# One bias table stored in eight parts instead of one, and two zero fills left out, in a one-core decoder step

### What does this kernel compute?

```python
(q, kc, vc, ksl, vsl, kw, vw, gts, hc, bc, cc, z), gate = modulate_project(xp, c_prompt, ada_w[l], ada_b[l], norm_g[l], w_in[l])
o_attn = nsa_prompt(q, gts, kc, vc, ksl, vsl, kw, vw, cmpw, rel_bias)
...
def compress(kv, pe, w1, w2):                      # 64 rows of K or V become one
    blocks = kv.reshape(b, l // BLK, BLK, g, d) + pe[None, None, :, None, :]
    flat = blocks.transpose(0, 1, 3, 2, 4).reshape(b, l // BLK, g, BLK * d)
    return jax.nn.silu(flat @ w1) @ w2
...
lg = jnp.einsum('bqghd,bwgd->bghqw', qs, k_win) + tab[t5_bucket(d_win)].transpose(2, 3, 0, 1)
```

### Which lines change?

The bias rows are stored by eight transfers of 384 KB, each with 16 of the 128 copies. They stand at products 1, 3, 5 and 7 of blocks 0 and 1, and each waits until the product before is done. SP's wait for `row_st` counts eight transfers. Both zero fills of `xp4` and the semaphore `xz` are gone, and with it SP's two waits.

```diff
-            sp.wait_ge(xz, 1)
             sp.wait_ge(kc_st, 32)
...
-            sp.wait_ge(xz, 2)
...
-            sp.wait_ge(row_st, 16)
+            sp.wait_ge(row_st, 16 * 8)
...
-            def store_bias():
+            def store_bias(q):
 
                 rv = rows
-                po.dma_start(rowd, bass.AP(rv.tensor, rv.offset, [list(rv.ap[0]), [0, P], [1, XW]])).then_inc(row_st, 16)
+                po.dma_start(rowd[:, 16 * q:16 * q + 16, :], bass.AP(rv.tensor, rv.offset, [list(rv.ap[0]), [0, 16], [1, XW]])).then_inc(row_st, 16)
...
-                    if n == 0 and i == 1:
-                        store_bias()
+                    if n < 2 and i % 2:
+                        po.wait_ge(*made(n, i - 1))
+                        store_bias(4 * n + i // 2)
...
-            po.memset(xp4[1][:, :, :, :], 0.0).then_inc(xz, 1)
...
-                    if n == NBLK - 1 and i == 3:
-                        dve.wait_ge(*made(n, 2))
-                        dve.memset(xp4[0][:, :, :, :], 0.0).then_inc(xz, 1)
```

More of the change, by code:

```diff
@@ L345, in build @@
         op_kept, op_hi = tail_t, tb_mm
-        out_st, xz = sem("out_st"), sem("xz")
+        out_st = sem("out_st")
         nout, prompt_out = [0], []
```

### What did one profiled run look like?

The page is one execution under the profiler, slowest core; times in us unless marked ns, Lnnn a source line. Parts: engine busy times, 40 slices in busy tenths (PEclk is TensorE's granted clock), DMA queues, the critical chain, the costliest instruction groups (busy, mean ns, idle before and its releaser), DMA issues.

```text
span 1500.7 us, 27906 instructions
## 1 busy us (share of the span) xinstructions
PE 1428.8 (95%) x10526; PEld 1232.9 (82%) x10526; DVE 962.7 (64%) x2310; ACT 704.1 (47%) x1546; POOL 235.1 (16%) x441
## 2 busy tenths in 40 slices
PE   4999899999999999989989989989999999999998
PEld 1899899999999999977767777777777766688886
DVE  2646688788787787857776576676566554643226
ACT  2423233332332323255677767777777756621111
POOL 1100020110101101131021232242231141000000
PEclk9999999999999999989999999999999999999999
DMA  9336552333333323596131321121121039963231
GB/s 353 100 113 114 71 149 60 99 92 77 107 79 92 94 57 107 140 329 216 59 105 29 84 70 43 46 83 43 38 57 29 22 113 343 275 199 98 84 88 36
DMA packets 169670, 164.76 MB, mean 110 GB/s; under 512 B 53645, under 2 KB 150029, under 8 KB 164161
## 3 DMA queue, kind: packets, MB, share of 16 engines
q1 hardware_dynamic: 153904, 94.11, 22.9%
q0 software_dynamic: 15632, 68.87, 15.0%
HBM read 131.27 MB, written 35.83 MB: 111 GB/s over the span
## 4 chain that ended last, share of the span: by engine, by line
PE 78%; DVE 9%; DMA 4%; ACT 4%; issue 3%; SPq 2%; DVEq 0%; POOL 0%; ACTq 0%
PE PS L1268 23%; PE PS L1634 12%; PE PS L1440 8%; PE PS L1405 7%; PE PS L1384 5%; PE PS L1320 4%; PE PS L1385 4%; PE PS L1225 2%; PE PS L1226 2%; PE PS L1227 2%; DMA wr<-in_w_in 1%; PE PS L1487 1%; PE PS L1591 1%; SPq L713 1%; PE PS L1431 1%
## 5 line engine op out<-in xcount | busy, mean ns | idle before, releaser
L1268 PE MATMUL PS<-bo,wsl 128*128 128x264 f32 x4104 | 501.4, 285 | 7.8 <-DVE yy L2188 3.8
L1268 PEld LDWEIGHTS PS<-bo,wsl 128*128 128x128 f32 x4104 | 499.8, 188 | 9.6 <-DVE yy L2188 4.3
L1895 ACT ACTIVATE pr<-PS,nm 128x640 f32<-128x640 f32 (+7 forms) x256 | 181.2, 709 | 44.6 <-DVE nm L2400 42.2
L1730 ACT ACTIVATE wsl<-wsum 128x512 fp32r<-128x512 f32 x105 | 65.6, 631 | 238.6 <-DVE wsum L2120 238.6
L1918 ACT ACTIVATE ptt<-PS 128x512 f32<-128x512 f32 x264 | 149.8, 601 | 44.0 <-PE PS L1405 43.7
L1405 PE MATMUL PS<-ident,pr 128*128 128x128 f32 x1056 | 148.1, 275 | 0.0
L1440 PE MATMUL PS<-ptt,kvt 128*64 128x256 f32 x1056 | 137.2, 391 | 0.0
L1405 PEld LDWEIGHTS PS<-ident,pr 128*128 128x128 f32 x1056 | 123.1, 142 | 9.0 <-ACT ptt L1918 0.4
L1440 PEld LDWEIGHTS PS<-ptt,kvt 128*64 128x64 f32 x1056 | 67.0, 137 | 41.4 <-issue 16.7
L2400 DVE CUSTOM_DVE_ANT_0 PS<-PS,near,nm 128x256 f32<-128x256 f32 x192 | 94.7, 493 | 6.8
L2399 DVE TENSOR_REDUCE nm<-PS 128x1 f32<-128x128 f32 (+5 forms) x128 | 70.6, 551 | 40.5 <-PE PS L1385 40.0
(11 more groups left out here) (360 smaller groups left out, 2379.9 us busy)
## 6 DMA issues: line engine op xcount, KB each, us to landing
wr<-in_w_in SPq DMA_DIRECT2D x32, 512.0 KB, 5.7
adaw<-in_ada_w SPq DMA_DIRECT2D x8, 1024.0 KB, 9.5
wr<-in_w_in SPq DMA_DIRECT2D x32, 256.0 KB, 4.6
q_stacked<-qp POOLq DMA_DIRECT2D x64, 128.0 KB
qb<-q_stacked SPq DMA_DIRECT2D x32, 256.0 KB, 3.1
mr<-mixed SPq DMA_DIRECT2D x16, 512.0 KB, 3.8
mixed<-yy POOLq DMA_DIRECT2D x16, 264.0 KB
xb<-in_x_prompt POOLq DMA_DIRECT2D x8, 512.0 KB, 4.5
```

The lines of the kernel that those rows point to most:

```text
L1268: ins = pe.matmul(PS[:, 2 * q + c, 0:H // 2], w[:, x, kk, :], b[:, y, kk, c * H // 2:(c + 1) * H // 2], start=(first and kk == 0 and x == ...
L1895: act.activation(pr[r][:, h, 0:k], score_cols(b0, w), ACT.Exp, scale=-1.0, bias=nm[:, r, h:h + 1], accum_out=rsum[:, r, h:h + 1]).then_inc ...
```

### What were the times without the change?

| | us |
|---|---|
| median of three runs | 1502.41 (1501.91 to 1504.21) |
| profiled execution, its own time | 1502.53 |
| its span in the profile | 1500.7 |
| PE busy | 1428.8 (95% of the span) |
| DVE busy | 962.7 (64%) |
| ACT busy | 704.1 (47%) |
| POOL busy | 235.1 (16%) |

### What was expected?

PE, holding 78% of the chain, bounds the kernel, so time is to be had only where it stands still. Weights 6.9 + fills 3.0 + clock 1.4 = 11.3 us off 1502.4 gave a stated 1491.5 us, range 1488.5 to 1497.5.

### What happened to the run time?

New time over old: 0.991, so faster.

The changed kernel takes 1491.51 us (median of six runs, 1485.97 to 1495.45) against 1503.03 us of the kernel before beside it (six runs, 1501.5 to 1506.35): 11.5 us less, a ratio of 0.991 with an interval of 0.9889 to 0.9932. The forecast was 1491.5, from 11.3 us in three terms. By that ratio it would be 13.5 us. Two more measurements of the same kernel beside the experiments gave 0.991 (0.9883 to 0.9937) and 0.9914 (0.989 to 0.9938), and 14.1 and 11.5 us by their medians; so the gain itself is known to some 3 us. The sum held, but two of its terms did not: the first place gave more than forecast and the second less.

The account below looks back on a forecast made before the run.

Parts of the forecast that it names:

- the first place: Projection, block 2's weights held behind POOL's bias store: storing in eight parts removes PE's waits, 6.9 us.
- the second: Compression stage, prompt-row loads waiting for DVE's zero fill: without fills 3.0 us, plus 1.4 us from the clock.
- rivals 1 (only the gaps): Block 2's weights move only in free gaps between parts, landing at about 168.5; 1495 us, chance 0.17.
- 2 (another reason): Block 2's weights were late through SP's own slow issues, so the parts give 0; 1498 us, chance 0.08.
- 4 (gaps too short): Gaps between parts cannot be used; block 2's weights land at 183.7, 12.2 us later; 1510 us, chance 0.06.
- The zero fills and the clock: Compression stage: PE's prompt-row wait shrinks by 3.0 us (2.0 to 3.2); clock falling less gives 1.4 us (0 to 3.8).
- the same chain of twelve issues with its landing ends at 638.67: Prompt-row loads: SP starts 3.82 us sooner and the last lands before PE is free at 639.43; 3.20 us wait gone.
- The clock's 1.4: PE's first turns, 642 to 650.8 us: a granted clock that falls less returns 1.4 us, bounds 0 and 3.8.
- rival 3: Compression stage: another wait, cached-row gathers or SP's issues behind w1, replaces the prompt rows'; 1495.5 us, chance 0.07.
- POOL's fill at 0: Compression stage: removing POOL's zero fill is worth 0, since V rows and gathers are read later; at most 1.9 us.
- The rule that spoke against the first part: DMA engines alternate packets between queues with work, so the store would not hold block 2's weights; result 1498 us.
- service by order of issue: DMA queues: transfers served in about issue order, so block 2's weights follow part four and land at 162.

Follow-up runs that it names:

- e7: Changed kernel with all eight bias-store parts issued one behind the other at block 0, product 1; 1503.12 us, ratio 1.0001.
- e3: Against e2: the one whole bias store issued later, at block 1, product 3, instead of block 0, product 1; 1502.63 us, ratio 0.9995.
- e4: Changed kernel with SP's twelve prompt-row loads issued ahead of the first quarter of w1 instead of behind it; 1494.80 us, ratio 0.9938.
- e2: Changed kernel with the one 3072 KB bias store back at its old place, so only the zero fills are gone; 1502.06 us, ratio 0.9995.
- e5: Changed kernel with POOL's zero fill of the V buffer and SP's wait for it put back; 1493.38 us, ratio 0.9932.
- e12: Changed kernel with prompt rows ahead of w1's first quarter, and w1's quarters 2 and 3 behind SP's wait for the query stores; 1497.95 us, ratio 0.9964.
- a0: The changed kernel measured again, unaltered, beside the experiments; 1489.10 us, ratio 0.991.

### Why was the prediction right, and where not?

**The mechanism of the first place** held in the main. Parts every 5.84 us (forecast 5.87); the weights behind part four, three quarters of them ahead of part five; ACT's copy at 162.22 (162); `query_low` ended at 198.9, against 201.6 at which PE would have wanted it; no wait for `near`. e7 and e3 show that the place of the issues in time does it, and rivals 1 (only the gaps), 2 (another reason) and 4 (gaps too short) would have left the copy at 168 or later. But of rival 1 only the number is refuted: while part five ran, the weights hardly moved (0.03 MB in 158 to 160 us). They came in time because the free gap was about 3 us, not 2.0: from 155 to 158 us POOL's queue moved 0.04 MB.

**Its size** was mis-sized: 6.9 us against 9.6. The sum took 5.88 and 1.01 us of idle time and left out the two waits of the same timeline that the earlier trace rows do not show, at 247.72 and 269.17 (0.15 and 0.77 us). And it left out that a stop costs more than its idle time: the product behind a wait lasts 3.18 us instead of 2.94. In these rows a matmul lasts 0.28 us on the mean and the next starts 0.12 us after it; this overlap of 0.16 us is lost at a stop and makes up most of the 0.24. Seven stops at 0.24 us are 1.7; 6.89 + 0.92 + 1.7 is 9.5.

**The zero fills and the clock**, 3.0 + 1.4 us, gave 1.1 to 2.2 in sum. The step that failed is "the same chain of twelve issues with its landing ends at 638.67". The issues came as forecast, but the engines were full (share 1.09 in the row at 631), and the last landing took 6.59 us instead of 4.68: the wait went down by 1.87 us and not by 3.0, less than the lower bound of 2.0. The prediction had named this risk and gave it 0.2 us. In e4, which issues the quarter of w1 behind these loads, the wait is gone. The clock's 1.4 was about right where it was read: from the first turn to the fourth pair PE took 640.64 - 631.96 = 8.68 us, against 652.86 - 642.63 = 10.23, 1.55 less. What the sum had no term for is what comes next: the wait at the second quarter of cached rows in e2, e3, e4 and e7 (the gather, as e4 names it), and the copies' wait at the same quarter. That is rival 3, given 0.07, and it came half true: it took 2 to 3 us of the 4.4.

**POOL's fill at 0** is not borne out. e5 lost 2.7 to 3.8 us of K stage by it in one profile, and its median is 1.4 to 4.3 us above those of the changed kernel; the intervals of the ratios overlap, and the cause is open.

So that the time came out on the point is luck: +2.7 and -2.2 to -3.3 cancelled, and the measured gain itself is known to some 3 us. What was earned is the direction and the first place.

**The rule that spoke against the first part.** The rows of e12 show turns of one packet each, 104 and 104. The Trainium skill ("DMA: Bandwidth & Descriptors", section "Queues, rings and completion order") says just that. In the changed kernel, part five and the weights do the same at 159 to 160 us, 25 packets and 23. So the prediction's service by order of issue is not what happens there. Its example for the rule, 216 to 218 us, shows both queues moving, but 582 packets and 58 are no turns of one each. Where SP's loads are issued behind much bias data, the traces do not show turns: their queue moved nothing while the store ran (e7's and e3's rows; the earlier trace rows). What keeps the queue out there, no run here tells.

### What carries over to other kernels?

Look for a large transfer whose data nobody needs soon and that is outstanding when an urgent one is issued; issue it in parts so short that the urgent transfer can bear the wait for one or two of them, since neither cutting it alone (e7) nor moving it whole (e3) helped. Price a removed stop of a full engine at its idle time plus the lost overlap at the restart (here 0.24 us a stop). Before counting a wait as gone, look up what lands next: where the DMA engines are full, a load that starts 4 us sooner lands 2 us sooner, and the next transfer in line takes the rest.

### What did the runs show of the hardware?

- **A store can shut out the other queue.** While the bias store ran, at about 102 GB/s with the engines 96% taken, SP's queue moved nothing, in one piece or in eight issued together; two of SP's issues took 5.22 and 8.22 us in the kernel before (chain, at 152.45 and 157.71) instead of some tenths. This was so where SP's loads were issued behind much of the store; the last of the weights, issued just ahead of part five (155.53 against 155.78), took turns with it. In the K stage, with POOL's gathers, both queues took turns packet by packet (e12), and then the queue with the small packets starved: 0.05 MB against 0.76 MB in 2 us.
- **A fall of the clock is a matter of the single execution.** The same kernel's stretch at 1104 to 1112 us, first in the first profile after and then in a0:

```profile
1104.00:1112.00 8.00, 6.64 (x48) 5.42 (x48) 5.18 (x18) 5.60 (x13) 1.46 (x4) 1.00 0.23 66
```
```profile
1104.00:1112.00 8.00, 6.78 (x34) 5.37 (x33) 5.37 (x22) 5.29 (x17) 1.81 (x5) 0.63 0.15 44
```

  The third number from the end, the granted clock, is 1.00 in one and 0.63 in the other, in the same program. The spans go with it: 1484.2 us at a mean clock of 0.991, 1492.2 at 0.984. This spread, 1486 to 1496 us, is nearly as large as the whole change, so single profiles of two kernels can't be compared by their ends, only stage by stage.
